# Wider rows and fewer transfers for the tokens and the key weights in a hybrid attention and expert-retrieval layer

## The chip, the cores and the metric

The kernel runs as one program on the 8 cores of one Trainium2 chip, each with its own copy of the weights and its own 32 latent tokens; the cores do not talk to each other. A core has five engines with an instruction stream each: TensorE (PE in the profile, its weight loads PEld), VectorE (DVE), ScalarE (ACT), GpSimd (POOL) and SyncE (SP). 16 transfer engines move data between memory and the core. The metric is the device time of the slowest core in microseconds.

## What is computed

One layer over 256 latent tokens and 256 context tokens of 1024 channels, cut to what matters here:

```python
mod_lat = (silu(c) @ w_ada + b_ada)            # 6 blocks of 1024: shift, scale, gate, twice
sh1, sc1, gt1, sh2, sc2, gt2 = split(mod_lat, 6)
h_lat = rmsnorm(x_lat, g[0]) * (1 + sc1) + sh1   # the context has its own modulation from c_ctx
q, k, v = projections of h_lat and h_ctx         # head group A: window attention; B: differential
y = concat(out_a, out_d) @ w_out
x_new = x_lat + gt1 * rmsnorm(y, g[1])
h2 = rmsnorm(x_new, g[2]) * (1 + sc2) + sh2
s = product-key scores of h2 @ peer_wq           # 8 heads, top 16 of 128 x 128 experts each
out = x_new + gt2 * rmsnorm(sum_k gate_k * gelu(h2 . u[e_k]) * v[e_k], g[3])
```

## The kernel before

Each core keeps all 512 tokens for the keys and its own 32 for the queries. The order of work is written out by hand, one function per engine, with semaphores between them; nothing is scheduled by a planner. All weights lie in one tensor in_all in the order in which SyncE fetches them (`pieces`, L89).

SyncE issues every plain transfer on one queue. First come four x tiles (L306, 128 tokens of 1024 channels each, so 128 rows of 4 KB, 512 KB), in the order 2, 0, 1, 3 (`X_ORDER`): tile 2 holds the core's own tokens. Then cst (constants and the conditions), and then the modulation weights in 24 pieces ada0 to ada23 of 1 MB (L303, rows of 8 KB), two to a block of 512 outputs. They go through a ring of four buffers, so from ada4 on SyncE waits until TensorE has used the piece four before (`ada_used`). Between them stand the key weights. These are 16 units of four 128 x 128 blocks; a transfer `load_wk` (L309) brings two units, 128 rows of 4 KB, 512 KB, and counts its own semaphore `wk_loaded`. After the first eight units come small tables, the query weights wqa, the last eight key units, and the rest of the modulation, value, output and product-key weights, each behind the wait that frees its place (L333: eight key units done; L342: queries done; L351: `ph_done`, the attention sums of h done).

TensorE works in this order: the modulation block 0 (ada0, ada1, L939), the transposes of the normalised x (L1011), block 1 (ada2, ada3), the turning of its rows into columns (L956), block 2 (ada4, ada5), key unit 0, columns, unit 1, block 3 (ada6, ada7), unit 2, columns, unit 3, then units 4 to 7, the queries (L1067), units 8 to 15 with two more blocks between, scores, the attention sums (L1125), values, output projection, and the product-key stage. A key unit is three products per block (L995 to L997), since the weights and the tokens are split into a high and a low part in float32r.

For that, ScalarE makes the high part of each unit (`key_weights_hi`, L463, waiting for `wk_loaded`) and VectorE the low part (L629). ScalarE also squares the x tiles for the norm as they land (L442), then makes SiLU of the conditions (L447), which block 0 needs; later it copies finished context keys (L486) between units 8 to 11. The modulated tokens come from VectorE (latent) and POOL (context, L382), in two halves of four chunks each; the second half needs block 3.

At the end POOL gathers 32 expert rows per token lane (8 KB each, u and v) through 15 buffers (L423), VectorE takes dot products (L904), and TensorE sums the weighted v rows.

Of the kernel before, what the change touches and what calls it, by code (L numbers as in the profile page):

```python
# [8 lines left out]
D = 1024  # L9
T = 256  # L10
CTX = 256
LC = T + CTX
P = 128
NC = D // P
HD = 64
# [19 lines left out]
NQ = T // NCORES  # L35
QCOLS = GRID_W // NCORES
WCOLS = QCOLS + WIN_C
NWIN = ROWS * WCOLS
NKEYS = CTX + NWIN
NA_TILES = 3  # L40
TILES = LC // P
X_ORDER = [CTX // P] + [t for t in range(TILES) if t != CTX // P]
REP = P // NQ


ADA_N = 512
# [5 lines left out]
UNITS = 2 * NC  # L52
KRING = 4
GT1, SC2, SH2, GT2 = 4, 6, 8, 10
# [8 lines left out]
C_ID, C_HM, C_I16, C_G0, C_LN, C_BIN, C_ONE, C_ALL, C_LAM, C_END = (  # L63
    0, 128, 140, 156, 164, 165, 181, 182, 183, 187)

Q_COS, Q_SIN, Q_END = 0, P, 3 * P

R_COS, R_SIN, R_MASK, R_END = 0, 256, 512, 512 + NWIN
# [20 lines left out]
def pieces():  # L89


    ada = [(f"ada{n}", P, 4 * ADA_N) for n in range(2 * ADA_BLOCKS)]
    keyed = [(f"wk{k}", P, 8 * P) for k in range(UNITS // 2)]
    x = [(f"x{t}", P, D) for t in X_ORDER]
    wqa, wo, wq = ([(f"{name}{k}", P, n * D) for k in range(of)]
                   for name, of, n in (("wqa", 2, 4), ("wo", 2, 4), ("wq", 4, 4)))
    gain = [(f"gain{k}", REP, D) for k in range(3)]
    return (x + [("cst", P, C_END + 2 * NC)] + ada[0:4] + keyed[0:1] + ada[4:6] + keyed[1:2] + ada[6:2 * GT1] + keyed[2:4]
            + [("rotq", NQ, Q_END), ("b", 8, ADA_N), gain[0], ("tab", HD // 2, R_MASK), ("mask", P, NWIN)] + wqa + keyed[4:]
            + ada[2 * GT1:2 * SC2] + [("bias", P, 2 * NWIN), wo[0]] + ada[2 * SC2:2 * SC2 + 2] + wq[1:2]  # L100
            + ada[2 * SC2 + 2:2 * SH2] + [gain[1], ("wv", P, NC * D), wo[1]] + ada[2 * SH2:2 * SH2 + 2] + wq[0:1]
            + ada[2 * SH2 + 2:2 * GT2] + wq[2:] + [("keys", P, 2 * PH * NK), gain[2]] + ada[2 * GT2:])


def program(nc, in_d, uv_d, out_d):
# [5 lines left out]
    at, size = {}, 0  # L111
    for name, rows_of, cols_of in pieces():
        at[name] = in_d[size:size + rows_of * cols_of].rearrange("(p n) -> p n", n=cols_of)
        size += rows_of * cols_of

    whole = ExitStack()
    with whole:
        def on(name, shape, dt=f32, stack=whole):
            return stack.enter_context(nc.sbuf_tensor(name, shape, dt))

        def sem(name):
            return whole.enter_context(nc.semaphore(name))
# [11 lines left out]
        wk = place13[:, 0:NC * D].rearrange("p (u c n) -> p u c n", u=UNITS, c=4)  # L134
        wo = place13[:, 0:NC * D].rearrange("p (c n) -> p c n", c=NC)
        wv = place13[:, NC * D:].rearrange("p (c n) -> p c n", c=NC)
        wqa = place2[:, :].rearrange("p (c n) -> p c n", c=NC)
        xN = place5[:, 0:TILES * D].rearrange("p (a n) -> p a n", a=TILES)
# [6 lines left out]
        ada = on("ada", [P, RING, 4, ADA_N])  # L145

        cst = on("cst", [P, C_END + 2 * NC])
        rotq = on("rotq", [P, Q_END])
        rep = on("rep", [P, P])[:, :]
        tab = on("tab", [P, R_END])  # L150
# [69 lines left out]
             "cst_loaded", "tab_loaded", "mask_loaded", "g1_loaded", "g2_loaded", "brow_loaded", "g3_loaded", "bias_loaded",  # L220
             "wv_loaded", "keys_loaded"])
        ada_loaded = [sem(f"ada_loaded{k}") for k in range(RING)]
        wk_loaded = [sem(f"wk_loaded{k}") for k in range(UNITS // 2)]
        wo_loaded = [sem(f"wo_loaded{k}") for k in range(2)]
        x_loaded = [sem(f"x_loaded{k}") for k in range(TILES)]
        wqa_loaded = [sem(f"wqa_loaded{k}") for k in range(2)]
        wq_loaded = [sem(f"wq_loaded{k}") for k in range(4)]
        last_ready, v_gathered = sem("last_ready"), [sem(f"v_gathered{k}") for k in range(HALVED + 1)]
# [53 lines left out]
        def units_of(b):  # L282

            return 5 + b if b < 4 else 2 * b + 2
# [11 lines left out]
        @block.sync  # L296
        def _(sp):
            def load_ada(first, last):
                for n in range(first, last):
                    if n >= RING:  # L300

                        sp.wait_ge(ada_used, n - RING + 1)
                    sp.dma_start(ada[:, n % RING, :, :].rearrange("p c n -> p (c n)"), at[f"ada{n}"]).then_inc(ada_loaded[n % RING], 16)  # L303

            for t in X_ORDER:
                sp.dma_start(xN[:, t, :], at[f"x{t}"]).then_inc(x_loaded[t], 16)  # L306
            sp.dma_start(cst[:, :], at["cst"]).then_inc(cst_loaded, 16)

            def load_wk(k):  # L309
                sp.dma_start(wk[:, 2 * k:2 * k + 2, :, :].rearrange("p u c n -> p (u c n)"),  # L310
                             at[f"wk{k}"]).then_inc(wk_loaded[k], 16)

            load_ada(0, 4)
            load_wk(0)
            load_ada(4, 6)
            load_wk(1)
            load_ada(6, 2 * GT1)
            load_wk(2)
            load_wk(3)
            sp.dma_start(rotq[0:NQ, :], at["rotq"]).then_inc(rotq_loaded, 16)  # L320
            sp.dma_start(brow[:, :], at["b"]).then_inc(brow_loaded, 16)
            sp.wait_ge(gg1_zeroed, 1)
            sp.dma_start(gg1[0:P:NQ, :], at["gain0"]).then_inc(g1_loaded, 16)
            sp.dma_start(tab[0:HD // 2, 0:R_MASK], at["tab"]).then_inc(tab_loaded, 16)
            sp.dma_start(tab[:, R_MASK:R_END], at["mask"]).then_inc(mask_loaded, 16)
            for k in range(2):
                sp.dma_start(wqa[:, 4 * k:4 * k + 4, :].rearrange("p c n -> p (c n)"), at[f"wqa{k}"]).then_inc(wqa_loaded[k], 16)
            for k in range(4, UNITS // 2):
                load_wk(k)
            load_ada(2 * GT1, 2 * SC2)  # L330
            sp.dma_start(bias[:, :, 0:NWIN], at["bias"].rearrange("p (a n) -> p a n", a=2)).then_inc(bias_loaded, 16)

            sp.wait_ge(k_units, units_of(3))  # L333
            sp.dma_start(wo[:, 0:4, :].rearrange("p c n -> p (c n)"), at["wo0"]).then_inc(wo_loaded[0], 16)
            load_ada(2 * SC2, 2 * SC2 + 2)


            def load_wq(k):
                sp.dma_start(wq[k // 2][:, 2 * (k % 2):2 * (k % 2) + 2, :].rearrange("p c n -> p (c n)"),
                             at[f"wq{k}"]).then_inc(wq_loaded[k], 16)  # L340

            sp.wait_ge(q_done, 1)  # L342
            load_wq(1)
            load_ada(2 * SC2 + 2, 2 * SH2)
            sp.wait_ge(k_units, UNITS)
            sp.wait_ge(g2m_zeroed, 1)
            sp.dma_start(g2m[0:P:NQ, :], at["gain1"]).then_inc(g2_loaded, 16)
            sp.dma_start(wv.rearrange("p c n -> p (c n)"), at["wv"]).then_inc(wv_loaded, 16)
            sp.dma_start(wo[:, 4:8, :].rearrange("p c n -> p (c n)"), at["wo1"]).then_inc(wo_loaded[1], 16)
            load_ada(2 * SH2, 2 * SH2 + 2)  # L350
            sp.wait_ge(ph_done, NC)  # L351
            load_wq(0)

            sp.wait_ge(att_done, 1)
            load_ada(2 * SH2 + 2, 2 * GT2)
            load_wq(2)
            load_wq(3)
            sp.dma_start(keys.rearrange("p r n -> p (r n)"), at["keys"]).then_inc(keys_loaded, 16)

            sp.wait_ge(h2_ready, 2)  # L360
            sp.dma_start(g2m[0:P:NQ, :], at["gain2"]).then_inc(g3_loaded, 16)
            load_ada(2 * GT2, 2 * ADA_BLOCKS)
            sp.wait_ge(out_ready, 1)
            sp.dma_start(out_d, fo[:, :]).then_inc(out_stored, 16)
            sp.wait_ge(out_stored, 16)
# [72 lines left out]
        @block.scalar  # L438
        def _(act):
            for t in X_ORDER:  # L440
                act.wait_ge(x_loaded[t], 16)
                nc.scalar.activation(hT[:, 2 * t:2 * t + 2, :].rearrange("p c t -> p (c t)"), xN[:, t, :],  # L442
                                     ACT.Square, accum_out=stat[:, S_X + t:S_X + t + 1]).then_inc(xsq_done, 1)

# [11 lines left out]

            def key_weights_hi(first, last):
                for u in range(first, last):
                    act.wait_ge(wk_loaded[u // 2], 16)
                    if u >= KRING:  # L460

                        act.wait_ge(k_units, u - KRING + 1)
                    nc.scalar.copy(wk_hi[:, u % KRING, :, :], wk[:, u, :, :]).then_inc(wk_hi_ready, 1)  # L463

            def tokens_hi(first, last):
                for c in range(first, last):
                    act.wait_ge(hl_ready, c + 1)
                    act.wait_ge(hc_ready, c + 1)
                    nc.scalar.copy(h_hi[:, c, :], hT[:, c, :]).then_inc(h_hi_ready, 1)

            key_weights_hi(0, 2)
            tokens_hi(0, 4)
            key_weights_hi(2, 4)
            key_weights_hi(4, 6)
            tokens_hi(4, 8)
            key_weights_hi(6, 8)
# [108 lines left out]
        def _(dve):  # L585
# [7 lines left out]
            v.memset(rotq[2 * NQ:P, Q_COS:Q_SIN], SCALE)  # L593
            v.memset(rotq[2 * NQ:P, Q_SIN:Q_END], 0.0).then_inc(rotq_set, 1)

            dve.wait_ge(x_loaded[X_ORDER[0]], 16)
            for g in range(REP):
                ins = v.tensor_copy(xq[NQ * g:NQ * (g + 1), :], xN[0:NQ, X_ORDER[0], :])
            ins.then_inc(xq_copied, 1)
# [738 lines left out]
```

## Time and profile before

| | us |
|---|---|
| median of 3 runs | 275.48 |
| lowest and highest | 274.50 and 275.51 |
| the profiled execution, whole time | 275.79 |
| its span, slowest core (core 0) | 274.0 |
| spans of cores 1 to 7 | 271.0, 272.8, 272.9, 273.5, 273.6, 272.4, 272.3 |
| TensorE busy on core 0 | 174.8 (64%) |
| VectorE busy | 126.7 (46%) |
| bytes moved by core 0 | 87.80 MB, mean 320 GB/s |

The profile is one execution, taken by the hardware on all cores; its page shows core 0. "Idle before" and "releaser" name what ended an engine's idle time. PEclk is the clock granted to TensorE as a share of 2.4 GHz. The DMA share is the mean busy time of the 16 transfer engines; in short stretches it can come out a little over 1. Packets are single rows; the queue named q1 carries the weights, q0 the gathers. The chain that ended last is followed back from the last instruction; a transfer in it lasts from its issue to its landing, so time behind other transfers in the queue counts in it.

### The profile page before, as it was taken

To read this page: it belongs to the slowest core of one execution; us is meant where nothing else is said; L and a number is where in the kernel's file an instruction comes from. 1 tells how busy PE (TensorE), PEld (TensorE's weight loads), DVE (VectorE), ACT (ScalarE), POOL (GpSimd) and SP (SyncE) were. 2 spreads that over 40 slices of the span, in tenths; PEclk is the share of its full clock that TensorE was granted. 3 is DMA by queue.
4 is the path that set the end of the run, shared out by engine and by line. 5 is a ranking of instruction groups with operands and counts; after the bars stand their busy time and mean duration, and the time that the engine had idled before them with its cause. 6 is when DMAs were issued, how large, how long until landed. Compare 5 with 4: busy or idle time off the path is not lost.

```text
span 274.0 us, 3450 instructions; the slowest of 8 cores (271.0 to 274.0 us)
## 1 busy us (share of the span) xinstructions
PE 174.8 (64%) x1318; PEld 88.8 (32%) x1318; DVE 126.7 (46%) x317; ACT 58.9 (21%) x140; POOL 56.2 (21%) x62
## 2 busy tenths in 40 slices
PE   0049699899999989999977920028575333333353
PEld 0006376686657855664212210001110000000011
DVE  2232742848263231203442079982895444445461
ACT  3713711663240250010232030030010000000010
POOL 2100400506000100000010017750377426000000
PEclk9999889999999999999987885559855555555555
DMA  5999999999999999999999999999999999999970
GB/s 153 327 321 337 346 321 351 330 336 340 337 319 355 322 377 340 328 321 315 301 341 323 353 338 298 328 337 338 350 340 347 336 343 334 337 349 347 318 266 20
DMA packets 12391, 87.80 MB, mean 320 GB/s; under 512 B 1796, under 2 KB 2084, under 8 KB 4184
## 3 DMA queue, kind: packets, MB, share of 16 engines
q1 hardware_dynamic: 7464, 54.04, 59.0%
q0 software_dynamic: 4912, 33.56, 36.1%
q8 instruction: 10, 0.16, 0.2%
q14 instruction: 5, 0.04, 0.1%
HBM read 87.46 MB, written 0.13 MB: 320 GB/s over the span
## 4 chain that ended last, share of the span: by engine, by line
PE 42%; DMA 28%; issue 20%; DVE 4%; POOL 3%; ACT 1%; SPq 1%; POOLq 0%; DVEq 0%; ACTq 0%
DMA ada<-in_all 15%; DMA place<-in_uv,expert 13%; PE PB L939 7%; PE PB L1125 6%; PE PB L995 4%; PE PB L996 4%; PE PB L997 4%; PE PB L1174 3%; PE PB L969 3%; PE PB L1057 2%; POOL place L408 2%; PE PB L1136 1%; PE PB L1067 1%; POOL place L382 1%; PE PB L1048 1%
## 5 line engine op out<-in xcount | busy, mean ns | idle before, releaser
L1202 PE MATMUL PB<-place,bias 128*32 128x256 f32 x256 | 33.7, 620 | 66.5 <-DVE bias L897 42.0
L904 DVE CUSTOM_DVE_ANT_0 place<-place,kT 128x1024 f32<-128x1024 f32 x32 | 39.3, 1228 | 30.7 <-DMA place<-in_uv,expert 29.8
L423 POOL DMA_INDIRECT place<-in_uv,expert x30 | 32.9, 1097 | 48.1 <-DVE expert L854 22.1
L939 PE MATMUL PB<-ada,cS 128*32 128x512 f32 x192 | 28.8, 679 | 21.7 <-DMA ada<-in_all 21.7
L1202 PEld LDWEIGHTS PB<-place,bias 128*32 128x32 f32 x256 | 7.4, 138 | 92.1 <-issue 92.1
L995 PE MATMUL PB<-h_hi,wk_hi 128*128 128x512 f32 (+1 forms) x64 | 24.0, 374 | 1.0 <-DVE h_lo L623 1.0
L579 ACT ACTIVATE gelu<-dots 128x1 f32<-128x1 f32 x32 | 6.5, 203 | 79.7 <-DVE dots L904 79.7
L996 PE MATMUL PB<-h_lo,wk_hi 128*128 128x512 f32 (+1 forms) x64 | 23.1, 361 | 0.0
L997 PE MATMUL PB<-h_hi,wk_lo 128*128 128x512 f32 (+1 forms) x64 | 23.1, 361 | 0.0
L373 POOL TENSOR_TENSOR arms<-stat,mhalf 128x1 f32<-128x1 f32 x4 | 2.2, 554 | 84.1 <-DVE stat L590 84.1
L1125 PE MATMUL PB<-place 128*128 128x384 f32 (+1 forms) x64 | 17.7, 435 | 0.0
L939 PEld LDWEIGHTS PB<-ada,cS 128*32 128x32 f32 x192 | 4.4, 115 | 32.2 <-issue 20.9
L995 PEld LDWEIGHTS PB<-h_hi,wk_hi 128*128 128x128 f32 x64 | 12.2, 191 | 6.4 <-issue 4.1
L382 POOL TENSOR_SCALAR place<-place,g1c,modc 128x256 f32<-128x256 f32 x8 | 7.0, 890 | 32.0 <-DVE g1c L646 32.0
L1125 PEld LDWEIGHTS PB<-place 128*128 128x128 f32 x64 | 10.8, 190 | 7.1 <-issue 1.3
L997 PEld LDWEIGHTS PB<-h_hi,wk_lo 128*128 128x128 f32 x64 | 12.2, 190 | 1.4
L996 PEld LDWEIGHTS PB<-h_lo,wk_hi 128*128 128x128 f32 x64 | 12.2, 190 | 1.1
L629 DVE TENSOR_TENSOR wk_lo<-place,wk_hi 128x512 fp32r<-128x512 f32 x16 | 11.4, 752 | 1.6 <-ACT wk_hi L463 1.6
L463 ACT CAST wk_hi<-place 128x512 fp32r<-128x512 f32 x16 | 9.3, 620 | 10.8 <-DMA place<-in_all 10.8
L969 PE MATMUL PB<-rows,rep 128*128 128x512 f32 x16 | 10.1, 731 | 1.6 <-DVE rows L616 1.6
L618 DVE COPY rows<-PB 128x512 f32<-128x512 f32 x4 | 2.8, 692 | 16.1 <-PE PB L939 16.1
L897 DVE TENSOR_SCALAR bias<-rep,gelu,gate 128x32 f32<-128x32 f32 x32 | 9.5, 297 | 0.1
(177 smaller groups left out, 218.5 us busy)
## 6 DMA issues: line engine op xcount, KB each, us to landing
ada<-in_all SPq DMA_DIRECT2D x24, 1024.0 KB, 16.4
place<-in_all SPq DMA_DIRECT2D x8, 2048.0 KB, 21.5
place<-in_all SPq DMA_DIRECT2D x12, 512.0 KB, 17.5
place<-in_all SPq DMA_DIRECT2D x1, 4096.0 KB, 20.9
place<-in_all SPq DMA_DIRECT2D x1, 1024.0 KB, 27.5
place<-in_uv,expert POOLq DMA_INDIRECT x30, 32.2
out_dram<-kTn SPq DMA_DIRECT2D x1, 128.0 KB, 1.7
cst<-in_all SPq DMA_DIRECT2D x1, 101.5 KB, 9.0
```

The lines of the kernel that those rows point to most:

```text
L382: nc.gpsimd.tensor_scalar(hT[:, c, 0:CTX], hT[:, c, 0:CTX], g1c[:, c, 1:2], shift(c, 1), ALU.mult, ALU.add).then_inc(hc_ready, 1)
L423: nc.gpsimd.indirect_dma_start(out=gather_buffer(s % GBUF), out_offset=None, in_=uv_d[:, :], in_offset=bass.IndirectOffsetOnAxis(ap=expert ...
L629: v.tensor_tensor(wk_lo[:, u, :, :], wk[:, u, :, :], wk_hi[:, u % KRING, :, :].bitcast(f32), ALU.subtract).then_inc(wk_lo_ready, 1)
L897: v.tensor_scalar(wS[:, s % 4, :], rep[:, 0:NQ], gelu[:, s:s + 1], gates[:, s:s + 1], ALU.mult, ALU.mult).then_inc(w_ready, 1)
L904: v.tensor_tensor_reduce(products, gather_buffer(s % GBUF)[:, 0:D], h2, 1.0, 0.0, ALU.mult, ALU.add, accum_out=dots[:, s:s + 1]).then_inc( ...
L939: last = mm(PB[bank][groups[g], :], cS[:, c, :], ada[:, n % RING, g, :], start=(half == 0), stop=(half == 1))
L969: mm(PB[late_bank(b)[1]][:, :], lat, rows[:, b % 2, :], start=True, stop=True).then_inc(bc_done, 1)
L995: mm(PB[bank][:, 0:n], wk_hi[:, u % KRING, e, :], h_hi[:, c, 0:n], start=(c == 0), stop=False)
L996: mm(PB[bank][:, 0:n], wk_hi[:, u % KRING, e, :], h_lo[:, c, 0:n], start=False, stop=False)
L997: last = mm(PB[bank][:, 0:n], wk_lo[:, u, e, :], h_hi[:, c, 0:n], start=False, stop=(c == NC - 1))
L1125: last = mm(out[:, 0:n], hN[:, t, c * P:(c + 1) * P], PT[:, t, 0:n], start=(t == 0), stop=(t == 2))
L1202: last = mm(PB[4][groups[g], 0:T], wS[:, s % 4, :], gather_buffer(s % GBUF)[:, D + T * g:D + T * (g + 1)], start=(s == 0), stop=(s == SLOT ...
```

## The change

x comes in two transfers of two tiles each, and the key weights in four transfers of four units each. Their rows in memory are laid out anew on the host, so that a row is 8 KB of consecutive data for one partition; bytes and places on the core stay the same. The x order becomes tiles 2 and 3, then 0 and 1. The semaphores follow: two for x, four for key weights, each counting a whole pair of tiles or a group of four units. The first group stands where units 0 and 1 stood, the second where units 4 to 7 stood; the transfer of units 2 and 3 between ada5 and ada6 is gone. No compute instruction is added, removed or moved.

```diff
-X_ORDER = [CTX // P] + [t for t in range(TILES) if t != CTX // P]
+X_ORDER = [2, 3, 0, 1]
...
-    keyed = [(f"wk{k}", P, 8 * P) for k in range(UNITS // 2)]
-    x = [(f"x{t}", P, D) for t in X_ORDER]
+    keyed = [(f"wk{k}", P, 16 * P) for k in range(UNITS // 4)]
+    x = [(f"x{t}", P, 2 * D) for t in X_ORDER[::2]]
...
-            for t in X_ORDER:
-                sp.dma_start(xN[:, t, :], at[f"x{t}"]).then_inc(x_loaded[t], 16)
+            for t in X_ORDER[::2]:
+                sp.dma_start(xN[:, t:t + 2, :].rearrange("p a n -> p (a n)"), at[f"x{t}"]).then_inc(x_loaded[t // 2], 16)
...
             def load_wk(k):
-                sp.dma_start(wk[:, 2 * k:2 * k + 2, :, :].rearrange("p u c n -> p (u c n)"),
+                sp.dma_start(wk[:, 4 * k:4 * k + 4, :, :].rearrange("p u c n -> p (u c n)"),
...
             load_ada(0, 4)
             load_wk(0)
-            load_ada(4, 6)
+            load_ada(4, 2 * GT1)
             load_wk(1)
-            load_ada(6, 2 * GT1)
-            load_wk(2)
-            load_wk(3)
...
-            for k in range(4, UNITS // 2):
+            for k in range(2, UNITS // 4):
                 load_wk(k)
...
-                act.wait_ge(x_loaded[t], 16)
+                act.wait_ge(x_loaded[t // 2], 16)
...
-                    act.wait_ge(wk_loaded[u // 2], 16)
+                    act.wait_ge(wk_loaded[u // 4], 16)
...
-            dve.wait_ge(x_loaded[X_ORDER[0]], 16)
+            dve.wait_ge(x_loaded[X_ORDER[0] // 2], 16)
...
-    shared |= {f"wk{k}": wk[k] for k in range(UNITS // 2)}
+    shared |= {f"wk{k}": wk[2 * k:2 * k + 2].transpose(1, 0, 2) for k in range(UNITS // 4)}
...
-        local |= {f"x{t}": tiles[t] for t in range(TILES)} | shared
+        local |= {f"x{t}": tiles[t:t + 2].transpose(1, 0, 2) for t in X_ORDER[::2]} | shared
```

On SyncE's queue, from the start of the program up to the first small table, there stood before (place5 holds x, place13 the key weights):

```order
L306 DMA place5<-in_all 128x1024 x4
L307 DMA cst<-in_all 128x203
L303 DMA ada<-in_all 128x2048 x4
L310 DMA place13<-in_all 128x1024
L303 DMA ada<-in_all 128x2048 [waits ada_used] x2
L310 DMA place13<-in_all 128x1024
L303 DMA ada<-in_all 128x2048 [waits ada_used] x2
L310 DMA place13<-in_all 128x1024 x2
L320 DMA rotq<-in_all 32x384
```

And in the same place now:

```order
L306 DMA place5<-in_all 128x2048 x2
L307 DMA cst<-in_all 128x203
L303 DMA ada<-in_all 128x2048 x4
L310 DMA place13<-in_all 128x2048
L303 DMA ada<-in_all 128x2048 [waits ada_used] x4
L310 DMA place13<-in_all 128x2048
L317 DMA rotq<-in_all 32x384
```

The units 2 and 3 have moved from behind ada5 to in front of ada4, and the units 4 to 7 are one transfer.

On ScalarE, from the first key weights to the first copied keys, there stood before (wk_hi is the high part of a unit, h_hi that of a chunk of tokens):

```order
L463 CAST wk_hi<-place13 128x512 [waits wk_loaded0] x2
L469 CAST h_hi<-place5 128x512 [waits hc_ready,hl_ready] x4
L463 CAST wk_hi<-place13 128x512 [waits wk_loaded1] x2
L463 CAST wk_hi<-place13 128x512 [waits k_units,wk_loaded2] x2
L469 CAST h_hi<-place5 128x512 [waits hc_ready,hl_ready] x4
L463 CAST wk_hi<-place13 128x512 [waits k_units,wk_loaded3] x2
```

And now:

```order
L460 CAST wk_hi<-place13 128x512 [waits wk_loaded0] x2
L466 CAST h_hi<-place5 128x512 [waits hc_ready,hl_ready] x4
L460 CAST wk_hi<-place13 128x512 [waits wk_loaded0] x2
L460 CAST wk_hi<-place13 128x512 [waits k_units,wk_loaded1] x2
L466 CAST h_hi<-place5 128x512 [waits hc_ready,hl_ready] x4
L460 CAST wk_hi<-place13 128x512 [waits k_units,wk_loaded1] x2
```

The casts keep their order; the pairs that waited for transfers 1 to 3 wait for 0 and 1.

## Rows read from the trace of the kernel before

**Rows 1.** The page's 40 slices: busy share of the transfer engines, in tenths.

```profile
DMA  5999999999999999999999999999999999999970
```

**Rows 2.** The chain that ended last: start in us, length in us, what.

```profile
21.18 11.66 DMA ada<-in_all
...
32.89 1.94 PE PB L939 x8
...
66.74 0.36 PE PB L995
...
121.86 3.67 PE PB L1136 x192
```

**Rows 3.** Timeline of SyncE, core 0: start, length of the issue, what.

```profile
6.30 0.65 SPq L310 DMA_DIRECT2D place<-in_all  x1
17.24 4.26 SPq L303 DMA_DIRECT2D ada<-in_all  x2
...
63.18 0.34 SPq L334 DMA_DIRECT2D place<-in_all  x1
...
121.89 0.33 SPq L339 DMA_DIRECT2D place<-in_all  x1
```

**Rows 4.** TensorE's waits, 33 to 125 us: total us, times, longest.

```profile
PE PB L939 <- DMA ada<-in_all: 2.2, 1, 2.2
PE PB L995 <- DVE h_lo L623: 1.0, 2, 0.7
PE PB L1048 <- ACT place L501: 0.9, 1, 0.9
```

**Rows 5.** Stretches of core 0; last three columns: granted clock, DMA share, GB/s.

```profile
2.00:9.00 7.00, 0.00 (x0) 0.00 (x0) 2.73 (x4) 2.31 (x5) 0.00 (x0) 1.00 0.88 258
20.00:60.00 40.00, 36.60 (x206) 25.08 (x199) 17.89 (x34) 17.14 (x32) 7.04 (x8) 0.96 1.00 337
122.00:125.00 3.00, 3.00 (x172) 3.00 (x168) 0.00 (x0) 0.38 (x1) 0.00 (x0) 1.00 0.81 268
163.00:167.00 4.00, 0.00 (x0) 0.00 (x0) 3.72 (x19) 0.00 (x0) 3.08 (x3) 0.50 0.90 291
```

**Rows 6.** Transfers in 57 to 59.5 us: packets, MB, rate, sizes; queue share.

```profile
DMA packets 225, 0.83 MB, mean 331 GB/s; under 512 B 24, under 2 KB 24, under 8 KB 224
...
q1 hardware_dynamic: 224, 0.82, 100.1%
```

**Rows 7.** The same in 205 to 255 us, gathers.

```profile
DMA packets 2338, 17.06 MB, mean 341 GB/s; under 512 B 257, under 2 KB 257, under 8 KB 257
```

**Rows 8.** Stretches of core 0 behind the wait for ada5.

```profile
33.00:36.00 3.00, 3.00 (x11) 1.15 (x12) 2.78 (x5) 1.53 (x3) 0.00 (x0) 0.50 1.06 359
36.00:39.00 3.00, 3.00 (x18) 2.56 (x17) 1.38 (x3) 0.00 (x0) 0.00 (x0) 0.98 0.97 309
```

**Rows 9.** A stretch of core 4.

```profile
122.00:125.00 3.00, 3.00 (x132) 2.13 (x120) 0.41 (x3) 0.46 (x2) 0.17 (x1) 1.00 1.04 355
```

**Rows 10.** Timeline of core 4: TensorE on ada5, SyncE's issue behind eight key units.

```profile
32.87 1.07 PE L939 MATMUL PB<-ada,cS 128*32 128x512 f32 x8 [1.86 <-DMA ada<-in_all]
...
61.68 0.34 SPq L334 DMA_DIRECT2D place<-in_all  x1
```

**Rows 11.** Timeline of core 0: ScalarE, TensorE and VectorE where transfers are awaited.

```profile
10.70 1.06 ACT L442 ACTIVATE place<-place 128x1024 f32<-128x1024 f32 x1 [0.24 <-DMA place<-in_all]
...
13.16 0.22 ACT L447 ACTIVATE cS<-cst 128x16 f32<-128x16 f32 x1
...
15.26 1.94 PE L939 MATMUL PB<-ada,cS 128*32 128x512 f32 x8 [15.26 <-DMA ada<-in_all]
...
49.19 1.75 ACT L469 CAST h_hi<-place 128x512 fp32r<-128x512 f32 x3 [4.60 <-POOL place L382]
...
58.69 0.62 ACT L463 CAST wk_hi<-place 128x512 fp32r<-128x512 f32 x1 [1.86 <-DMA place<-in_all]
...
61.02 1.83 DVE L629 TENSOR_TENSOR wk_lo<-place,wk_hi 128x512 fp32r<-128x512 f32 x2
```

More of the change, by code:

```diff
@@ L97, in pieces @@
     gain = [(f"gain{k}", REP, D) for k in range(3)]
-    return (x + [("cst", P, C_END + 2 * NC)] + ada[0:4] + keyed[0:1] + ada[4:6] + keyed[1:2] + ada[6:2 * GT1] + keyed[2:4]
-            + [("rotq", NQ, Q_END), ("b", 8, ADA_N), gain[0], ("tab", HD // 2, R_MASK), ("mask", P, NWIN)] + wqa + keyed[4:]
+    return (x + [("cst", P, C_END + 2 * NC)] + ada[0:4] + keyed[0:1] + ada[4:2 * GT1] + keyed[1:2]
+            + [("rotq", NQ, Q_END), ("b", 8, ADA_N), gain[0], ("tab", HD // 2, R_MASK), ("mask", P, NWIN)] + wqa + keyed[2:]
             + ada[2 * GT1:2 * SC2] + [("bias", P, 2 * NWIN), wo[0]] + ada[2 * SC2:2 * SC2 + 2] + wq[1:2]
@@ L222, in program @@
         ada_loaded = [sem(f"ada_loaded{k}") for k in range(RING)]
-        wk_loaded = [sem(f"wk_loaded{k}") for k in range(UNITS // 2)]
+        wk_loaded = [sem(f"wk_loaded{k}") for k in range(UNITS // 4)]
         wo_loaded = [sem(f"wo_loaded{k}") for k in range(2)]
-        x_loaded = [sem(f"x_loaded{k}") for k in range(TILES)]
+        x_loaded = [sem(f"x_loaded{k}") for k in range(TILES // 2)]
         wqa_loaded = [sem(f"wqa_loaded{k}") for k in range(2)]
```

## The prediction, made before the changed kernel ran

> **What bounds the kernel now.** I read the page's slices first, then the chain that ended last, then what stands behind each of its long steps. In the slices the DMA share stands at nine tenths from the second slice to the last but two [rows 1]: the core moves its data nearly without a pause, so the end can only move if bytes flow faster or if the transfer engines get a new pause. In the chain the reader is to see that a transfer of modulation weights ends just before 33 us, and that from there to 126 us almost all of it is TensorE [rows 2]. The piece ada5 is issued at 21.18 and TensorE starts on it at 32.89. Between 33 and 125 us TensorE waits for no other transfer; its other waits sum to 1.9 us and are released by ScalarE and VectorE, which hang on TensorE's own earlier results [rows 4]. So what shifts 32.89 shifts the end of that stretch, 121.86, by as much.
>
> Whether that reaches the end is told by the transfer engines' share. On core 0, the slowest, SyncE waits until 121.89 to issue the next weights [rows 3]; in 122 to 125 the share is 0.81, and where the gathers start, in 163 to 167, it is 0.90 [rows 5]. The queue already runs dry there: a later TensorE means a longer dry spell. On core 4 the share of 122 to 125 is full [rows 9]: some cover is left there.
>
> **The change, part by part.** The time of the profiled execution is 275.79 us: a span of 274.0 and 1.8 around it. That is 0.31 above the median of 275.48; I add the change to the median.
>
> *First key weights.* wk0 grows from 512 KB to 1 MB and stays ahead of ada4 and ada5 in the queue (issued at 6.30, those from 17.24 on [rows 3]). The share from 20 to 60 us is 1.00 [rows 5], so the queue is never empty and everything behind wk0 lands later by 128 rows of 4 KB, 0.524 MB. At the 337 GB/s of that stretch [rows 5] this is 0.524 / 0.337 = 1.56 us. ada4 and ada5 land 1.56 later; ada6 and ada7 land when they did, since the two units that stood in front of them have only moved further ahead. TensorE's wait, 2.2 us at ada5 until now, becomes 3.8 over the two pieces, and it takes ada5 up at 34.45: **+1.56 us**. Units 2 and 3 arrive earlier, but TensorE needs them only behind the block of ada5 and two other units, so that gives nothing.
>
> *Second key weights.* Units 4 and 5 now land with 6 and 7, again 1.56 us later than they did. ScalarE's next work behind their casts, the token casts at 49.19, waited 4.60 us for POOL [rows 11]; that hides it. Without that cover it would be 1.56.
>
> *Third and fourth.* Unit 8 lands 1.56 us after the 58.69 at which ScalarE took it [rows 11]. Behind ScalarE's wait stand a copy of finished keys, the rotary products of VectorE, and the splits of units 8 and 9. Those splits ended at 61.02 + 1.83 = 62.85 [rows 11], and TensorE began on unit 8 at 66.74 [rows 2]: 3.9 us of cover for 1.56. Cost nothing.
>
> *x in two transfers.* Both pairs have landed when the last single tile did, but then two squares are left to do in place of one. A square is 1.06 [rows 11], with its readout some 1.2; the SiLU that follows ended at 13.16 + 0.22 = 13.38 and would end at 14.6, before TensorE first started, on ada0, at 15.26 [rows 11]. The normalised tiles are needed only after ada0 and ada1. Cost nothing; were that cover gone, 1.2.
>
> *Rows of 8 KB.* 6.29 MB change from 4 to 8 KB. A stretch of nothing but 4 KB rows, 57 to 59.5 us, runs at 331 GB/s with its queue at 100% [rows 6]; one of nothing but 8 KB rows (gathers) at 341 [rows 7]. If all of that were the rows, it would save 6.29 / 0.331 - 6.29 / 0.341 = 0.55 us, of which 2.62 / 6.29, or 0.23, flows ahead of ada5 and can count, since TensorE waits for nothing of the rest. On the other side stands the stretch of 20 to 60 us, 337 with both kinds in it; it can as well be nothing, or a loss of as much by the scatter between such stretches. I take -0.1. Six issues fewer on SyncE are nothing, since the queue has work whenever they come.
>
> *Passing it on.* On core 0 the queue is dry at 122 us, so 1.46 passes in full; the other end is core 4, where a full queue could swallow all of it up to the gathers, 0. Core 0 is the slowest core by 0.4 us, so I stay near the first end and take 0.1 off: +1.35.
>
> **Sum:** 1.56 - 0.1 - 0.1 = +1.35 us; 275.48 + 1.35 = **276.8**. A measurement of this kernel can tell about 0.5% (1.38 us) from no change, so the forecast lies at that edge, just within.
>
> **Rivals.**
> - *The low clock lasts longer (slower).* On core 0 the granted clock is 0.50 in 33 to 36 us (1.2 of 2.4 GHz), behind the wait for ada5, and back at 0.98 in 36 to 39 [rows 8]. Its block on ada5 takes 1.94 us [rows 2]. Core 4 starts that block at 32.87, 0.02 us earlier, does it in 1.07, and reaches the issue that waits for eight key units at 61.68, where core 0 needs until 63.18 [rows 3, 10]: one such stretch costs 1.5 us. After the change the waits in front, over both pieces, are 1.6 us longer, so the clock may fall earlier and stay low for one stretch more: 276.8 + 1.5 = 278.3. It decides if the clock is still 0.50 from 3 us after TensorE's start on ada5. Against it: core 0 pays for one such stretch already, and the dense work behind ada5 is the same.
> - *The start speeds up (gain).* From 2 to 9 us, where x flows, the rate is 258 GB/s at a share of 0.88 [rows 5]. If the 4 KB rows are to blame, the 1.81 MB would take 5.4 in place of 7.0 us at 337 GB/s, every ada piece would land 1.6 earlier, and ada5 would be back where it was: 276.8 - 1.6 = 275.2. Against it: the same rows run at 331 GB/s at 57 us [rows 6], so the start is slow for another reason. The Trainium skill (page "DMA: Bandwidth & Descriptors", section "Rules for kernel authors") asks for 128 partitions and at least 1 MiB per transfer for the most bandwidth; by that rule this rival would win, and the key weights would gain too. The trace does not agree in mid-kernel, where transfers of 512 KB keep the queue at 100% [rows 6]; for the first 9 us no run here shows it yet.
> - *The delay is swallowed.* Where a core's pause meets cores that are still full, as core 4 is, its own transfers may run faster afterwards, and the end depends on the sum of all bytes: 275.7, some +0.2. For it: core 4 has the earlier TensorE by 1.5 us and still ends within 0.5 us of core 0.
>
> **How the numbers follow.** The forecast has 0.55: with 0.5 us to either side for row price and cover it spans 276.3 to 277.3, and a little under half of it lies above 276.86. The clock has 0.17, the start 0.13, the swallowed delay 0.15. Slower by over 0.5%: 0.25 of the forecast and all of the clock, 0.42. Faster by over 0.5% (below 274.1): some of the start, if key weights gain too, and a little of the swallowed delay, 0.08. Within 0.5%: 0.50. The range goes from the gain at the start to most of the longer low clock, 275.0 to 278.2.
>
> **What would show it.** Right: TensorE starts on ada5 near 34.4 after waits on ada4 and ada5 that sum to about 3.8; the issue that waits for eight key units comes near 64.7, the one that now comes at 121.89 near 123.3; the DMA share of 122 to 125 falls below 0.81. Clock rival: 0.50 also in 37 to 40. Start rival: the last square starts before 10 us and ada0 is taken up before 14.5. Swallowed: the issues are late, yet the span is within 0.3 us of 274.0. The forecast is wrong if ada5 lands as before, since the whole sum hangs on it, or if ScalarE's longer train of squares holds up ada0.

## The result and the profile after

The changed kernel takes 277.17 us (median of 4 runs, 276.16 to 277.41), the kernel before 275.40 (median of 4). The ratio is 1.0073, with a 95% interval of 1.0050 to 1.0096: slower, by 1.8 us (0.64%) as the two medians by themselves have it. The profiled execution of the changed kernel took 276.16 us; it is the fastest of the four, only 0.37 above the profiled one of before. So the two traces show where time goes, and the size at the end is read from the medians. The slowest core is now core 2, with a span of 274.3, and the lines below are that core's. Before it was core 0, so where a number is compared the mean over the eight cores is given as well.

The page's slices and packets:

```profile
PEclk9999959999999999999999985558855555555555
DMA  6999999999999999995999999999999999999980
...
DMA packets 11527, 87.80 MB, mean 320 GB/s; under 512 B 1700, under 2 KB 1988, under 8 KB 2552
```

The bytes and the mean rate are what they were, 87.80 MB at 320 GB/s. Two things are new. The DMA share has a hole in the 19th slice (123 to 130 us), where it stood at nine tenths [rows 1], and the clock is low in the whole slice of 34 to 41 us, where core 0 was back at 0.98 from 36 us on [rows 8].

The chain that ended last: start, length, what.

```profile
21.22 12.54 DMA ada<-in_all
33.81 1.94 PE PB L936 x8
...
69.08 0.36 PE PB L992
...
124.20 3.67 PE PB L1133 x192
...
131.16 22.90 DMA place<-in_all
154.10 1.97 PE PB L1171 x16
...
162.47 10.12 DMA place<-in_uv,expert
```

These answer to [rows 2]. ada5 takes 12.54 from its issue instead of 11.66. TensorE is 0.92 later at ada5 than core 0 was before, 2.34 later at unit 8 (69.08 against 66.74), and still 2.34 later at the attention sums (124.20 against 121.86). So the whole loss arises before 69 us, and only part of it is the wait: the rest is the clock, below. From 131 us on the chain now holds a weight transfer on which TensorE waits, and then the gathers.

TensorE around ada5 (start, length, operation, idle before and what ended it):

```profile
31.14 1.06 PE L936 MATMUL PB<-ada,cS 128*32 128x512 f32 x8 [1.68 <-DMA ada<-in_all]
33.81 1.94 PE L936 MATMUL PB<-ada,cS 128*32 128x512 f32 x8 [1.60 <-DMA ada<-in_all]
35.67 0.80 PE L992 MATMUL PB<-h_hi,wk_hi 128*128 128x512 f32 x1
...
39.26 0.63 PE L994 MATMUL PB<-h_hi,wk_lo 128*128 128x512 f32 x1
...
41.93 0.39 PE L994 MATMUL PB<-h_hi,wk_lo 128*128 128x512 f32 x1
```

Both pieces are waited for, 3.28 us in sum where 2.2 were [rows 4]. Then the block and the first key products run at half speed: a product takes 0.63 us at 39.26 and 0.39 at 41.93.

Stretches of core 2 (busy times; last three columns granted clock, DMA share, GB/s):

```profile
2.00:9.00 7.00, 0.00 (x0) 0.00 (x0) 1.61 (x3) 1.64 (x4) 0.00 (x0) 1.00 0.93 254
20.00:60.00 40.00, 35.78 (x195) 24.55 (x188) 17.60 (x33) 15.75 (x29) 7.07 (x8) 0.91 1.00 341
33.00:36.00 3.00, 2.19 (x9) 0.53 (x10) 1.72 (x4) 1.28 (x3) 0.00 (x0) 0.54 1.03 352
36.00:39.00 3.00, 3.00 (x8) 2.33 (x8) 2.31 (x4) 0.00 (x0) 0.00 (x0) 0.50 1.03 350
39.00:42.00 3.00, 3.00 (x17) 2.54 (x16) 0.00 (x0) 0.00 (x0) 0.00 (x0) 0.82 0.97 319
122.00:125.00 3.00, 3.00 (x56) 1.93 (x58) 0.56 (x1) 0.48 (x1) 0.00 (x0) 1.00 0.34 142
```

The clock stays at 1.2 GHz through 36 to 39 us. The DMA share of 122 to 125 us is 0.34, against 0.81 and 1.04 on the two cores shown of before [rows 5, 9].

SyncE, start and length of an issue: behind eight key units, and behind `ph_done`.

```profile
65.53 0.34 SPq L331 DMA_DIRECT2D place<-in_all  x1
...
124.23 0.33 SPq L336 DMA_DIRECT2D place<-in_all  x1
```

ScalarE, where transfers are awaited:

```profile
10.77 1.06 ACT L439 ACTIVATE place<-place 128x1024 f32<-128x1024 f32 x1 [1.22 <-DMA place<-in_all]
11.83 1.04 ACT L439 ACTIVATE place<-place 128x1024 f32<-128x1024 f32 x1
14.27 0.22 ACT L444 ACTIVATE cS<-cst 128x16 f32<-128x16 f32 x1
51.53 1.76 ACT L466 CAST h_hi<-place 128x512 fp32r<-128x512 f32 x3 [6.00 <-POOL place L379]
60.17 0.62 ACT L460 CAST wk_hi<-place 128x512 fp32r<-128x512 f32 x1 [0.99 <-DMA place<-in_all]
```

Two squares now follow the last x transfer and SiLU ends at 14.49, close to the 14.6 of the prediction, and unit 8 is taken up at 60.17, 1.48 later [rows 11].

The same places as means over the eight cores, each core read from its own timeline:

| us, mean of 8 cores | before | after | later by |
|---|---|---|---|
| TensorE starts on ada0 | 15.00 | 15.08 | 0.08 |
| on ada4 | 29.32 | 30.50 | 1.18 |
| on ada5 | 32.50 | 33.60 | 1.10 |
| issue behind eight key units | 62.34 | 64.19 | 1.85 |
| issue behind `ph_done` | 121.05 | 122.91 | 1.86 |
| first gather packet | 163.65 | 165.09 | 1.44 |
| last gather packet's end | 266.16 | 266.51 | 0.35 |
| transfer engines idle in 118 to 132 us (from the packets' busy times) | 0.32 | 1.71 | 1.39 |

From ada5 to the first of the two issues a core takes 28.8 to 29.3 us where the granted clock stays at 1.00, and 30.3 to 30.7 with one stretch at 0.50. Before, three cores kept the full clock (28.8 on two, 29.3 on one) and five took 30.3 to 30.4. After, the clock falls on all eight: seven take 30.3 to 30.7, core 2 31.7. So the later start gives 1.10 and the longer way 0.75, nearly all of it the clock's, and both pass unchanged to 122 us; there they become idle transfer engines. In this execution the gathers then took 1.1 us less than in the profiled one of before, which 1% of their rate over 101 us accounts for. The other three executions of the changed kernel took 277.05 to 277.41, so it is taken for the scatter of one execution; their gathers were not traced.

### The profile page after: what moved, and what is told of

It is laid out like the page before. It is cut to its first block, busy times and chain, and to the rows that moved or that the text cites. A ratio compares the mean times of both kernels' runs of the same rounds, so it can differ in the third digit from the quotient of the medians.

```text
span 274.3 us, 3444 instructions; the slowest of 8 cores (271.4 to 274.3 us)
## 1 busy us (share of the span) xinstructions
PE 173.2 (63%) x1318; PEld 89.3 (33%) x1318; DVE 126.7 (46%) x317; ACT 58.6 (21%) x140; POOL 58.0 (21%) x62
## 2 busy tenths in 40 slices
DMA packets 11527, 87.80 MB, mean 320 GB/s; under 512 B 1700, under 2 KB 1988, under 8 KB 2552
## 4 chain that ended last, share of the span: by engine, by line
PE 35%; DMA 32%; issue 23%; POOL 3%; DVE 2%; SPq 1%; ACT 1%; POOLq 0%; DVEq 0%; ACTq 0%
DMA place<-in_uv,expert 14%; DMA ada<-in_all 10%; DMA place<-in_all 8%; PE PB L1122 6%; PE PB L936 5%; PE PB L992 5%; PE PB L994 4%; PE PB L993 4%; PE PB L1054 2%; POOL place L405 2%; PE PB L1133 1%; PE PB L1064 1%; POOL place L379 1%; PE PB L1045 1%; PE PB L966 1%
## 5 line engine op out<-in xcount | busy, mean ns | idle before, releaser
L901 DVE CUSTOM_DVE_ANT_0 place<-place,kT 128x1024 f32<-128x1024 f32 x32 | 39.3, 1227 | 31.2 <-DMA place<-in_uv,expert 30.7
L420 POOL DMA_INDIRECT place<-in_uv,expert x30 | 34.0, 1132 | 46.4 <-DVE expert L851 19.1
L936 PE MATMUL PB<-ada,cS 128*32 128x512 f32 x192 | 28.8, 688 | 20.6 <-DMA ada<-in_all 20.6
L992 PE MATMUL PB<-h_hi,wk_hi 128*128 128x512 f32 (+1 forms) x64 | 24.6, 385 | 0.9 <-DVE h_lo L620 0.9
L966 PE MATMUL PB<-rows,rep 128*128 128x512 f32 x16 | 8.4, 618 | 1.6 <-DVE rows L613 1.6
```

The source lines that it names most:

```text
L420: nc.gpsimd.indirect_dma_start(out=gather_buffer(s % GBUF), out_offset=None, in_=uv_d[:, :], in_offset=bass.IndirectOffsetOnAxis(ap=expert ...
L901: v.tensor_tensor_reduce(products, gather_buffer(s % GBUF)[:, 0:D], h2, 1.0, 0.0, ALU.mult, ALU.add, accum_out=dots[:, s:s + 1]).then_inc( ...
L936: last = mm(PB[bank][groups[g], :], cS[:, c, :], ada[:, n % RING, g, :], start=(half == 0), stop=(half == 1))
L966: mm(PB[late_bank(b)[1]][:, :], lat, rows[:, b % 2, :], start=True, stop=True).then_inc(bc_done, 1)
L992: mm(PB[bank][:, 0:n], wk_hi[:, u % KRING, e, :], h_hi[:, c, 0:n], start=(c == 0), stop=False)
```

## The experiments

Three theories stood at the start. *Queue*: the 0.5 MB moved in front of ada4 and ada5 is all, and rows and transfer sizes are nothing. *Pairs*: the merged transfers themselves cost something (a longer train of squares, later units). *Clock*: the wait's length matters through TensorE's clock more than by itself. Each run is compared with runs of the kernel before on the same chip; the chips differ, 275.4 to 279.0 us for the same kernel. All of them in one table, ahead of the single ones:

| run | ratio to before | 95% interval | ada5 | to the issue | issue behind `ph_done` |
|---|---|---|---|---|---|
| x_only | 0.9991 | 0.9962 to 1.0020 | 33.00 | 29.8 | 121.61 |
| first_as_before | 0.9997 | 0.9967 to 1.0026 | 32.76 | 29.5 | 120.99 |
| keys_only | 1.0056 | 1.0035 to 1.0076 | 34.47 | 31.0 | 124.15 |
| order_only | 1.0023 | 1.0000 to 1.0047 | 34.56 | 30.9 | 124.19 |
| order_more | 1.0112 | 1.0093 to 1.0130 | 35.64 | 31.0 | 125.30 |
| delay_pe | 1.0141 | 1.0115 to 1.0167 | 32.52 | 32.2 | 123.47 |
| warm_after | 1.0221 | 1.0196 to 1.0246 | 35.90 | 28.8 | 123.44 |
| warm_before | 1.0058 | 1.0039 to 1.0076 | 33.99 | 28.8 | 121.53 |
| after_again | 1.0015 | 0.9987 to 1.0043 | 34.61 | 30.7 | 124.07 |
| order_again | 1.0027 | 1.0001 to 1.0054 | 34.56 | 30.8 | 124.04 |
| late_tensor | 1.0079 | 1.0051 to 1.0107 | 33.14 | 33.3 | 125.19 |
| one_first | 1.0005 | 0.9978 to 1.0031 | 32.18 | 29.9 | 120.87 |

The last three columns are means over the cores of one profiled execution, in us.

**One half of the change at a time.** x_only gives the kernel before the two transfers for x:

```diff
...
-            for t in X_ORDER:
-                sp.dma_start(xN[:, t, :], at[f"x{t}"]).then_inc(x_loaded[t], 16)
+            for t in X_ORDER[::2]:
+                sp.dma_start(xN[:, t:t + 2, :].rearrange("p a n -> p (a n)"), at[f"x{t}"]).then_inc(x_loaded[t // 2], 16)
...
```

> Only x comes in two transfers of 8 KB rows; the key weights stay in eight transfers of 4 KB rows. Theory Queue (ada4 and ada5 land late because units 2 and 3 stand ahead of them): no change, within 0.4 us of before, TensorE on ada5 at 32 to 33 us, the issue behind eight key units at 61 to 64 us on average 62.3. Rival Pairs (the squares of two tiles at once, or a slower start with wider rows, hold up the first block): most of the +1.8 us, with TensorE's first block later than 15.4 us. Rival Start (wider rows speed the start): 1 us or more faster, last square before 10 us.

keys_only is the changed kernel with x as before:

```diff
...
-            for t in X_ORDER[::2]:
-                sp.dma_start(xN[:, t:t + 2, :].rearrange("p a n -> p (a n)"), at[f"x{t}"]).then_inc(x_loaded[t // 2], 16)
+            for t in X_ORDER:
+                sp.dma_start(xN[:, t, :], at[f"x{t}"]).then_inc(x_loaded[t], 16)
...
```

> Only the key weights come in four transfers of 8 KB rows; x stays in four. Theory Queue: all of the change, +1.3 to +2.0 us (ratio 1.005 to 1.0075), ada5 taken up at 33.5 to 35, the issue behind eight key units on average near 64.2. Rival Pairs: no change, within 0.4 us.

x in two transfers costs nothing that these runs can tell: 0.9991. On the mean of the cores ada0 is 0.35 us later than in keys_only (15.90 against 15.55), so the start is not faster, and ada5 stays at 33.00. The keys carry the loss, 1.0056; their ada5 is 1.47 later than that of x_only on the same chip.

**Only the order.** order_only keeps all transfers and rows of before and issues units 2 and 3 ahead of ada4:

```diff
...
             load_wk(0)
-            load_ada(4, 6)
             load_wk(1)
-            load_ada(6, 2 * GT1)
+            load_ada(4, 2 * GT1)
             load_wk(2)
...
```

> Every transfer is as in the kernel before, 512 KB with 4 KB rows; only the second key transfer is issued ahead of ada4 in place of behind ada5. Theory Queue: +1.3 to +2.0 us, as with the whole change, because it is the half megabyte ahead of ada4 and ada5 that counts. Rival Rows (the size of rows and transfers, or landing as one, makes the difference): within 0.4 us of before.

first_as_before is the changed kernel with the first group taken apart again, in its old two places:

```diff
...
             load_ada(0, 4)
-            load_wk(0)
-            load_ada(4, 2 * GT1)
+            load_first(0)
+            load_ada(4, 6)
+            load_first(1)
+            load_ada(6, 2 * GT1)
             load_wk(1)
...
```

> The whole change, except that units 0 to 3 come in two transfers of 4 KB rows in their old places; x and units 4 to 15 have 8 KB rows. Theory Queue: the loss is gone, within 0.4 us of before, ada5 at 32 to 33 us. Rival Rows: a good part of it stays, +0.7 us or more, or, if wide rows are faster by 0.5 us as one pair of rows bounds it, 0.3 us faster than before.

TensorE, core 0 of first_as_before: ada4 and ada5, then the stretches behind.

```profile
30.31 1.07 PE L944 MATMUL PB<-ada,cS 128*32 128x512 f32 x8
32.99 1.06 PE L944 MATMUL PB<-ada,cS 128*32 128x512 f32 x8 [1.62 <-DMA ada<-in_all]
```

```profile
33.00:36.00 3.00, 3.00 (x17) 1.82 (x18) 3.00 (x6) 2.30 (x5) 0.09 (x1) 1.00 1.01 324
36.00:39.00 3.00, 3.00 (x19) 2.61 (x18) 1.84 (x4) 0.00 (x0) 0.00 (x0) 1.00 1.04 341
```

With the first group at its old places and everything else changed, ada4 is not waited for on core 0, the clock does not fall there (it falls on three of the eight cores), and the loss is gone: 0.9997, with an interval apart from that of keys_only on the same chip. So three of the four key transfers of 1 MB, and x, show no cost, to within the 0.3% of the interval. The order alone gives the delay of TensorE to 0.1 us (34.56 and 124.19 against 34.47 and 124.15). Its time, though, came out at 0.6 us, less than half the 1.6 of keys_only and short of the 1.3 to 2.0 that Queue expected; the two intervals overlap. The comparison is made again below, with the whole change beside its order.

**More of the same.** order_more issues three of the old transfers ahead of ada4, another 0.524 MB:

```diff
...
             load_wk(0)
-            load_ada(4, 6)
             load_wk(1)
-            load_ada(6, 2 * GT1)
             load_wk(2)
+            load_ada(4, 2 * GT1)
             load_wk(3)
...
```

> Transfers as in the kernel before (512 KB, 4 KB rows), but the first three key transfers all ahead of ada4: 1 MB more ahead of ada4 and ada5 than before, twice that of the change. Theory Queue: ada5 is taken up 3.1 us later than before, at 35.5 to 36.5, the issue behind eight key units comes 3 to 4.5 us later, and 122 us cannot cover that: +2.5 to +4 us (ratio 1.009 to 1.014). Rival Swallowed (a later TensorE costs little, and the loss of the change has another cause): within 1 us of before.

ada5 is another 1.1 later than in order_only, the issue behind `ph_done` too (125.30), and the loss grows to 3.1 us. The dose works in the direction of Queue, and both expectations of Queue, for ada5 and for the time, were met. The second half megabyte added less than 1.56 to the start, but the two runs were on different chips.

**The clock by itself.** warm_after puts 12 products of a constant tile ahead of each of the two waits of the changed kernel, warm_before 16 ahead of ada5 in the kernel before:

```diff
...
                     n = 2 * b + half
+                    if b == 2:
+                        for _ in range(12 if half == 0 else 12):
+                            nc.tensor.matmul(PB[7][:, 0:P], ident, ident, start=True, stop=True)
                     pe.wait_ge(ada_loaded[n % RING], 16 * (n // RING + 1))
...
```

> The changed kernel, with 12 products of 128 x 128 (identity, into an unused bank) on TensorE ahead of each of its waits for ada4 and ada5, so that it is not idle there. Theory Queue with the low clock as part of the loss: the granted clock stays at 1.00 in 33 to 39 us, from ada5 to the issue behind eight key units it takes 28.8 us in place of 30.4 to 31.7, and of the loss of 1.8 us 0.7 to 1.5 are won back (ratio to before 1.001 to 1.004). Queue alone, clock without effect on the end: the ratio stays at 1.005 to 1.0075.

> The kernel before, with 16 such products on TensorE ahead of its wait for ada5. If the low clock behind that wait costs time before the change too: 28.8 us from ada5 to the issue behind eight key units on all cores (five of eight took 30.3), 0.3 to 0.9 us faster than before (ratio 0.997 to 0.999). If the transfer engines alone set the end: within 0.2 us of before.

TensorE, core 4 of warm_after:

```profile
33.53 2.94 PE L935 MATMUL PB<-cst 128*128 128x128 f32 x24
36.41 1.06 PE L939 MATMUL PB<-ada,cS 128*32 128x512 f32 x8
...
128.38 0.40 PE L947 MATMUL PB<-brow,cst 8*32 8x128 f32 x3
132.90 0.64 PE L947 MATMUL PB<-brow,cst 8*32 8x128 f32 x5 [4.12 <-issue]
```

Both show the size of the clock term on TensorE's way cleanly: with TensorE kept busy the granted clock is 1.00 and the way from ada5 to the issue takes 28.8 us on all sixteen cores seen, against 30.3 to 31.7 in the changed kernel. As a cure both failed. The products outlast the wait: 12 of them, which the profile counts as 24 operations, take 2.94 us by the first row, where the wait was 1.6. So ada5 starts 2.3 and 1.5 us later than in the traces without them. And warm_after has a new hole: in the middle of the bias products at 128 us TensorE stands 4.12 us with no releaser, on all eight cores, between 2.05 and 4.36. warm_before has such a stop on all eight cores too, 0.16 to 1.08 long, 0.75 on average. That and an issue behind `ph_done` 0.48 later would make 1.2 of the 1.6 us that it loses, if all of it passed on; the rest is not settled. What the clock alone costs at the end is therefore not isolated by any run.

**A later TensorE without the queue.** delay_pe puts 17 products behind key unit 3 of the kernel before:

```diff
...
+            for _ in range(17):
+                mm(PB[7][:, 0:P], ident, ident, start=True, stop=True)
             pe.wait_ge(lam_ready, 1)
...
```

> The kernel before, with 17 products of 128 x 128 (identity times identity, into an unused bank) behind key unit 3 on TensorE: about 1.9 us more of TensorE's time at 50 us, as much as the change delays its issue behind eight key units on average; no transfer is moved. If a later TensorE is what costs the time: +1.0 to +1.9 us (ratio 1.0035 to 1.007). If it is swallowed and the order of the queue costs by itself: within 0.5 us of before.

TensorE on core 1, and the transfer queues there in 128 to 133 us (packets, MB, share of 16 engines):

```profile
128.57 0.33 PE L1144 MATMUL PB<-cst,kTn 128*128 128x128 f32 x1
132.48 0.37 PE L1144 MATMUL PB<-cst,kTn 128*128 128x128 f32 x1 [3.57 <-issue]
133.49 5.82 PE L1153 MATMUL PB<-place,kTn 128*32 128x512 f32 x32 [0.64 <-DVE kTn L785]
```

```profile
q1 hardware_dynamic: 130, 1.53, 92.8%
q8 instruction: 1, 0.02, 2.7%
```

The 17 products took 3.96 us there, twice what was planned. The run lost 3.9 us, far more than the 2.4 that its issue behind `ph_done` is late. The stop from 128.90 to 132.48 stands between two transposes that ran back to back before; all eight cores have it (0.90 to 3.57 us), and after it the output projection takes 5.82 instead of 3.64. A packet of the instruction queue runs in that gap, from 128.88 to 131.02. The run is therefore no measure of a late TensorE, and it was made again without an added instruction. late_tensor lets key unit 4 wait for all eight low halves of the tokens:

```diff
...
-                        pe.wait_ge(h_lo_ready, c + 1)
+                        pe.wait_ge(h_lo_ready, NC if half else c + 1)
...
```

> The kernel before, with TensorE waiting for all eight low token parts ahead of key unit 4 in place of one after the other; no instruction and no transfer is added or moved. That holds TensorE back by some 2.1 us at 51 us (it starts unit 4 near 53.9 in place of 50.9, and loses waits of 1.0). If the late TensorE as such costs the time: the issue behind eight key units 2 us later, the DMA share of 122 to 125 down to 0.5 to 0.9, +1.0 to +2.0 us (ratio 1.0035 to 1.007). If the time of the kernel with added products (1.0141) came from TensorE's delay alone: +3 us or more. If a late TensorE is swallowed: within 0.5 us of before.

TensorE's waits on core 0 from 33 to 125 us (total, times, longest):

```profile
PE PB L995 <- DVE h_lo L623: 3.3, 1, 3.3
```

The wait cost more than planned (from ada5 to the issue 32.25 at the least, where 28.8 was the way at full clock), and on core 0 the low clock follows it (0.50 in 57 to 60 us). No stop at 128 us appears, and the transfer engines idle 1.59 us in 118 to 132. The time is 2.2 us longer. TensorE, at `ph_done` 4.3 us later than in one_first on the same chip (125.19 against 120.87), does this alone, with the transfers as they were: about half a us at the end for each us.

**The change again, beside its order alone.** after_again is the changed kernel without an edit, order_again the edit of order_only, both on one chip:

> The changed kernel once more, beside the next one on one chip. +1.3 to +2.0 us (ratio 1.005 to 1.0075). If wide rows or merged transfers cost beyond the order of the queue, as the earlier pair of runs (1.0056 for the merged key weights, 1.0023 for the order alone) may mean, it is 0.8 us or more slower than the kernel with the old transfers in the new order; by theory Queue the two are within 0.4 us of each other.

> The kernel before with its second key transfer ahead of ada4, 512 KB transfers and 4 KB rows throughout, once more. Theory Queue: +1.3 to +2.0 us and within 0.4 us of the changed kernel. Rival Rows: +0.5 us or less.

TensorE and SyncE, core 0 of order_again:

```profile
30.89 1.06 PE L938 MATMUL PB<-ada,cS 128*32 128x512 f32 x8 [1.40 <-DMA ada<-in_all]
34.07 1.93 PE L938 MATMUL PB<-ada,cS 128*32 128x512 f32 x8 [2.12 <-DMA ada<-in_all]
...
65.50 0.34 SPq L333 DMA_DIRECT2D place<-in_all  x1
...
124.22 0.33 SPq L338 DMA_DIRECT2D place<-in_all  x1
```

The two have the same trace at every place of the table, 124.07 and 124.04 at `ph_done`, 0.99 and 1.00 us of idle transfer engines in 118 to 132, and the same time within their intervals. The gap between keys_only and order_only did not repeat, and its sign turned. So TensorE's delay is the order's alone, and no cost of merged transfers or 8 KB rows shows beyond the intervals. In size both expectations were missed: the loss is 0.4 and 0.75 us on this chip, which takes 279 us for the kernel before, where 1.3 to 2.0 were expected (see the last section).

**A version that might win.** If 0.5 MB ahead of ada4 costs, taking 0.25 MB away could gain. one_first leaves only unit 0 there:

```diff
...
             load_ada(0, 4)
-            load_wk(0)
+            load_unit(0)
             load_ada(4, 6)
+            load_unit(1)
             load_wk(1)
...
```

> The other way round: only unit 0 (256 KB) stands ahead of ada4, unit 1 follows ada5 in its own transfer, and ScalarE makes unit 1's high part behind the first token casts. ada4 and ada5 land 0.78 us earlier than before, the wait for ada5 is about 1.4 in place of 2.2, and on more cores the clock stays at full level: the issue behind eight key units 0.8 to 2 us earlier. The queue is dry for only 0.3 us on average at 122 us before, so that is the most that can be won: 0 to 0.5 us faster (ratio 0.998 to 1.0). By the rival that small transfers and rows cost by themselves: 0.5 us slower or more.

ada5 is earliest of all runs (32.18) and the transfer engines idle for 0.03 us in 118 to 132; the time is 1.0005. So with that hole closed an earlier TensorE gains nothing that these runs can tell. No version faster than the kernel before was found.

## Why the prediction was right, and where it was off

The forecast was 276.8, just within the 0.5% that a measurement can tell; measured were 277.17, just beyond, +1.8 against the +1.35 of its sum.

- **First key weights, +1.56.** Right in cause: order_only makes the delay and first_as_before takes it away. In size, the waits on ada4 and ada5 summed to 3.28 on core 2 where 3.8 was forecast. TensorE was 1.10 later at ada5 in the first pair of traces, and 1.5 to 1.7 later on the chip of x_only, first_as_before and keys_only. The start scatters over the eight cores by some 1.8 us (31.8 to 33.6 before), so the one mean of 1.10 is no evidence against 1.56.
- **Second to fourth groups, nothing.** Right. Unit 8 landed 1.48 later and TensorE came to it without a wait; ScalarE still waits for POOL ahead of its token casts, 6.00 us.
- **x in two transfers, nothing.** Right, within the interval: x_only at 0.9991. SiLU ended at 14.49 where 14.6 was forecast.
- **Rows of 8 KB, -0.1.** Nothing: after_again and order_again agree within 0.2%, with 4 and 8 KB rows. The stretch with 4 KB rows at 331 GB/s against 341 [rows 6, 7] was scatter, or at least gave no time. The rival that the start speeds up fell too. From 2 to 9 us core 0 did move 293 GB/s instead of 258, and took ada0 up 0.7 us earlier; but core 2 moved 254 where it had moved 265, and over the eight cores ada0 was not earlier (15.08 against 15.00). The Trainium skill ("DMA: Bandwidth & Descriptors", section "Rules for kernel authors") asks for at least 1 MiB per transfer for the most bandwidth; here 512 KB transfers behind a full queue did as well.
- **The low clock: the step that was off.** It was a rival with a chance of 0.17, priced at one stretch more on the slowest core, and argued away since core 0 "pays for one such stretch already". The price was right, 1.5 us from 28.8 to 30.3. But the argument looked at the one core that paid: three of eight cores paid nothing before, and all eight pay now, core 2 nearly twice. Only core 2, now the slowest, shows the rival's sign, 0.50 also in 37 to 40 us; the others stand at 0.78 to 1.00 there. That is +0.75 in the mean and belonged into the sum: 1.10 + 0.75 = 1.85, and with 1.56 for the first term 2.3.
- **Passing it on, nearly in full.** Right for the medians of this pair: 1.86 us late at `ph_done`, 1.39 more of idle transfer engines, 1.8 us at the end. The share of 122 to 125 fell on seven of eight cores, to 0.34 on core 2. The profiled pair alone would have said "swallowed", with spans of 274.3 and 274.0: that sign of the rival, as the prediction put it, was met in one execution and not in the other three. On two other chips the rival came nearer to the truth. There the issue behind `ph_done` came 2.5 to 3.2 us later than in the runs of the same chip without the delay (x_only, first_as_before, one_first), and the end came 0.4 to 1.6 us later by the table (keys_only, order_only, after_again, order_again). So how much of the delay passes on is right here only for the pair that was forecast.

So the mechanism and its place held. That the total came so close is in part luck: one term of the sum (the clock, 0.75) was left to a rival, and the first term came out 0.46 smaller in the profiled pair.

## What to carry to other kernels

In a queue that is never empty, merging two transfers is a change of order: everything between them lands later by the bytes that have moved ahead, and that is to be set against the first engine that waits. Look for the wait on all cores, not on the slowest alone, and add what the clock does behind a longer wait. Larger transfers and rows gained nothing here, where the transfer engines were already full; a queue with gaps was not tried.

## What the runs showed of the hardware that was not expected

- **Idle TensorE before 33 us can cost almost as much again as the wait itself.** Before the change, five cores that waited 2.05 to 2.56 us for ada5 then had one stretch at 1.2 GHz and took 1.5 us longer; three that waited 1.54 to 2.26 kept the full clock, so the length of the wait alone does not decide. After it, the cost was 2.9 where the clock stayed low for two stretches (core 2, 31.72 against 28.81).
- **Added instructions can make a stop elsewhere.** 17 and 24 products before 56 us made TensorE stop for 0.90 to 4.36 us around 130 us, more than 70 us later; 16 gave stops of 0.16 to 1.08. On core 1 of delay_pe a packet of the instruction queue (16 KB) took 2.7% of 16 engines over 5 us there, 2.2 us of one engine. In all 24 cores of delay_pe, warm_after and warm_before TensorE goes on 1.3 to 1.6 us after such a packet has ended. In the kernel before such packets begin at 126 to 129 us as well and no stop follows; late_tensor, with no product added, has none either. That TensorE waits there for its own instructions fits all of this; no run moved the packet by itself.
- **The same delay passes on differently from chip to chip.** The changed kernel stands at 1.0073 where the kernel before takes 275.4, and at 1.0015 where it takes 279.0, with the low clock on all eight cores in both and the issue behind `ph_done` at 122.91 and 124.07. The transfer engines' idle time in 118 to 132 us was 1.71 and 0.99. That slower transfers leave the queue fuller when TensorE comes late would fit these two, but keys_only does not join them: on a chip that takes 279.0 as well it stands at 1.0056, with 0.96 of idle. The cause is open.
